# Squares, query halves, search rounds and the router's input in the head loop of a sparse attention block, placed anew

## The chip, the cores and the metric

One core of a Trainium2 chip runs one program. The metric is the device time of one execution in microseconds (us), the median of several runs. The engines are TensorE (PE, its weight loads PEld), VectorE (DVE), ScalarE (ACT), GpSimd (POOL) and SyncE (SP), which here only issues DMAs.

## The reference, cut to what matters

A trunk of two layers on 1024 tokens of width 1024: a convolution module, a mixture of experts, a sparse attention, a mixture of experts, and a final norm. The change is in the sparse attention and in what it hands to the last mixture of experts:

```python
# per block of 128 tokens
score = where(admissible, sum_heads(relu(qi . ki) * wi), -inf)
_, idx = lax.top_k(score, 256)                 # 256 keys per token
p = softmax(where(valid, q . k[idx] * HEAD_DIM ** -0.5, -inf))
h = h + (p @ v[idx]) @ w_out                   # 16 heads of 64, 4 kv heads
# the router of the experts, on the normed rows
t = rms_norm(h, ffn_norm_g)                    # h * rsqrt(mean(h*h) + eps) * g
g_logits = t @ w_group + b_group               # 4 groups
e_logits = t @ w_router + b_router             # 32 experts, 8 in a group
# best group, its two best experts, softmax weights
```

## The kernel before, in words

The program runs four blocks one after the other with a barrier between them: convolution, experts, attention, experts. The attention block projects the tokens, scores the keys, and then runs the **head loop**, around which the whole change lies.

The 1024 tokens are 8 tiles of 128 rows (`T = 8`), with 16 heads (`H = 16`). A step `s` of the loop is one head of one tile: tile `s // 16`, head `s % 16`; `NS` is 128. Tile `i` sees `128 * (i + 1)` keys, so steps get longer from tile to tile. The loop is written once for each engine, with the same count of steps, and each engine executes its list in order. Semaphores tie them together. In step `s`:

- TensorE: query-key products of step s + 2 (L1267, in two parts, high and low half of K, into one of two PSUM buffers), transposes of the probabilities of s (`turn`, L1276), probabilities times V of s - 1 (L1286).
- VectorE: `masked` (L1514) of s + 2: products plus bias into the probabilities' buffer, with the row's minimum; then search rounds, see below.
- ScalarE: copy of the transposed probabilities out of PSUM (L1109, one PSUM buffer, so the next transposes wait for it), then Exp of s + 2 (L1104).

Work on the tile just finished is hung into fixed steps of the next tile, by lags. At step 0 VectorE divides the head outputs by the sums (L1553, L1556); at step 1 TensorE transposes them; at step 3 (`WO_LAG`) TensorE multiplies them with `w_out` (L1296, 32 instructions), and VectorE adds the residual and writes the rows `h` (L1523, `output`). At step 5 (`SQ_LAG`) ScalarE squares and sums the rows (L1136) and makes the high half of the next tile's queries (`q_to_high`, L1078 and L1079); GpSimd then makes the low half (L967) and SP shifts both in place by DMA. At 6 VectorE takes the mean (L1530), at 7 ScalarE the root (L1129), at 8 VectorE the normed rows (L1534, L1540), which SP stores to DRAM (L894) for the experts' gather; at 10 TensorE transposes the normed rows, at 12 it multiplies them with the router's weights (L1307, 16 instructions), and VectorE copies the logits (L1546).

The top 256 keys of tiles 2 to 7 are **searched** on VectorE. Tiles 2, 3 and 4 take 32 rounds of MAX8 and MATCH_REPLACE8 each (L1491, L1494); 64 of these run before the loop, the 32 of tile 4 in it. Tiles 5, 6 and 7 (`BITS`) find a threshold by bisection before the loop and need 7 last pieces each in it (`finish_bits`, L1463 to L1481). The function `spread` deals these rounds to the steps in proportion to the time that `step_of_pe` leaves over `step_of_dve`, two linear guesses of a step's length in each engine, with 1500 added for the projection's step. By it, tile 0 has rounds in steps 6 and 15; tiles 1, 2 and 3 have 9, 11 and 10 rounds of tile 4's search, 5, 6 and 5 of them in step 3; the pieces have 2 or 3 in step 3 and the others in single steps.

After the loop VectorE chooses the experts for all tiles at once (`choose_experts`, L165 to L179; it is the function that the convolution block also uses, there for 4, 2 and 2 tiles), from constants that GpSimd makes after the last addition (`front_constants`). The tiles for the choice (`Front`) lie in the ring of weight buffers. The barrier and the last expert block follow.

The order of SP's queue in tile i: wait for the addition of tile i - 2, load the residual rows of tile i, shift the low query halves of tile i, store the normed rows of tile i - 2.

## Time and profile before

| what | before |
|---|---|
| median of 3 runs | 2560.6 us (2558.37 to 2561.74) |
| the profiled execution, its own time | 2558.63 us |
| its span, first to last instruction | 2556.6 us |
| TensorE busy | 2283.2 us, 89% of the span |
| VectorE busy | 1899.5 us, 74% |
| ScalarE busy | 1616.4 us, 63% |
| GpSimd busy | 389.0 us, 15% |
| mean granted TensorE clock | 0.939 |

Times in the rows further down count from the span's start. The head loop lies between 1397 and 1870 us, the choice of the experts ends at 1890.6. An instruction's idle time is that of its engine just before it; the name behind the arrow is what ended it. The granted clock is 1.00 for 2.4 GHz and 0.50 for 1.2 GHz.

### The profile page before, as it was taken

What the parts mean: (1) busy time and instruction counts of PE and PEld (TensorE: products, weight loads), DVE (VectorE), ACT (ScalarE), POOL (GpSimd) and SP (SyncE); (2) the same over time, 40 slices, a digit from 0 to 9 for tenths busy, and PEclk for the clock granted to TensorE, in tenths of its full rate; (3) what the DMA queues carried; (4) which work ended last, traced back from release to release, by engine and by line L of the source; (5) the groups of instructions that cost most, each with busy time, mean ns of one, the idle gap of its engine ahead of it and who ended that gap; (6) DMA issues with size and microseconds to landing.
All of it is one profiled execution on the core that took longest, in us unless ns stands there. A gap on an engine that the chain in (4) does not pass through costs nothing. (4 is left out here: it accounts for less than half of the span.)

```text
span 2556.6 us, 30515 instructions
## 1 busy us (share of the span) xinstructions
PE 2283.2 (89%) x10330; PEld 1689.8 (66%) x10330; DVE 1899.5 (74%) x2488; ACT 1616.4 (63%) x2137; POOL 389.0 (15%) x328
## 2 busy tenths in 40 slices
PE   7999597699999999579999889999949999999991
PEld 4444186488888888455545666788727888888881
DVE  5999853799999988555778465444248999999885
ACT  2454551588888887414888444556417888888872
POOL 0888600100000000200322000000000000000002
PEclk9999798799999999789999699999969999999995
DMA  9200000999999999660002100000049999999995
GB/s 311 86 0 1 11 33 35 363 401 398 400 399 400 400 401 400 231 219 1 1 5 98 33 26 25 26 26 26 9 153 377 399 399 400 399 401 399 402 346 214
DMA packets 230373, 553.08 MB, mean 216 GB/s; under 512 B 15417, under 2 KB 31873, under 8 KB 230048
## 3 DMA queue, kind: packets, MB, share of 16 engines
q1 hardware_dynamic: 213632, 500.30, 52.2%
q0 software_dynamic: 13824, 50.34, 5.1%
q10 hardware_dynamic: 2832, 1.34, 0.2%
q8 instruction: 49, 0.80, 0.1%
q14 instruction: 36, 0.29, 0.0%
HBM read 497.42 MB, written 58.20 MB: 217 GB/s over the span
## 5 line engine op out<-in xcount | busy, mean ns | idle before, releaser
L2056 DVE TENSOR_TENSOR m_ring_low<-ring,m_hw 128x1024 fp32r<-128x1024 f32 x768 | 910.9, 1223 | 80.5 <-ACT m_hw L1790 75.2
L1790 ACT ACTIVATE m_hw<-ring 128x1024 fp32r<-128x1024 f32 x768 | 796.6, 1059 | 198.0 <-PE ps L93 142.9
L91 PE MATMUL ps<-m_hw,m_xhl 128*128 128x512 f32 x1024 | 411.7, 402 | 8.4 <-DVE m_xhl L2072 8.4
L93 PE MATMUL ps<-m_hw,m_xhl 128*128 128x512 f32 x1024 | 406.1, 397 | 0.0
L92 PE MATMUL ps<-m_ring_low,m_xhl 128*128 128x512 f32 x1024 | 405.2, 396 | 0.0
L1749 POOL DMA_INDIRECT m_xg<-hr_dram,m_toku x64 | 69.7, 1090 | 1187.1 <-PE ps L1893 990.6
L463 PE MATMUL ps<-c_hnT,ring 128*128 128x512 f32 x512 | 224.0, 598 | 5.6 <-DMA ring<-in_conv_w_in_dram 4.3
L91 PEld LDWEIGHTS ps<-m_hw,m_xhl 128*128 128x128 f32 x1024 | 193.9, 189 | 52.5 <-DVE m_xhl L2072 9.6
L1109 ACT ACTIVATE ring<-ps 128x1024 f32<-128x1024 f32 (+7 forms) x144 | 99.2, 689 | 201.2 <-PE ps L1276 200.5
L93 PEld LDWEIGHTS ps<-m_hw,m_xhl 128*128 128x128 f32 x1024 | 193.9, 189 | 45.9
L92 PEld LDWEIGHTS ps<-m_ring_low,m_xhl 128*128 128x128 f32 x1024 | 194.1, 190 | 43.6
L91 PE MATMUL ps<-m_hw,m_hhl 128*128 128x512 f32 x512 | 208.1, 406 | 7.0 <-DVE m_ring_low L2056 7.0
L597 DVE SCALAR_TENSOR_TENSOR ps<-c_upad,c_taps,ps 128x1024 f32<-128x1024 f32 x156 | 201.2, 1290 | 5.2
L93 PE MATMUL ps<-m_hw,m_hhl 128*128 128x512 f32 x512 | 203.5, 398 | 0.0
L92 PE MATMUL ps<-m_ring_low,m_hhl 128*128 128x512 f32 x512 | 203.1, 397 | 0.0
L1514 DVE CUSTOM_DVE_ANT_0 ring<-ps,a_bias 128x128 f32<-128x128 f32 (+7 forms) x128 | 96.1, 756 | 138.5 <-PE ps L1267 130.7
L463 PEld LDWEIGHTS ps<-c_hnT,ring 128*128 128x128 f32 x512 | 97.8, 192 | 127.5 <-issue 125.9
L303 POOL TENSOR_TENSOR c_cT<-c_cT,ring 128x1024 f32<-128x1024 f32 x67 | 158.3, 2362 | 73.5 <-ACT ring L355 64.5
L1286 PE MATMUL ps<-a_V,ring 128*128 128x64 f32 x1152 | 151.9, 280 | 4.1 <-DVE ring L1556 4.1
L1174 PE MATMUL ps<-ring 128*128 128x512 f32 x352 | 153.3, 592 | 0.0
L1286 PEld LDWEIGHTS ps<-a_V,ring 128*128 128x128 f32 x1152 | 149.2, 203 | 5.4 <-issue 5.4
L1276 PE MATMUL ps<-ident,ring 128*128 128x128 f32 x704 | 112.3, 293 | 35.5 <-ACT ring L1109 28.0
(294 smaller groups left out, 3422.6 us busy)
## 6 DMA issues: line engine op xcount, KB each, us to landing
ring<-in_moe_w_gate_dram SPq DMA_DIRECT2D x64, 2048.0 KB, 16.7
ring<-in_moe_w_up_dram SPq DMA_DIRECT2D x64, 2048.0 KB, 17.1
ring<-in_moe_w_down_dram SPq DMA_DIRECT2D x64, 2048.0 KB, 15.9
y_dram<-m_y SPq DMA_DIRECT2D x64, 512.0 KB, 14.4
ring<-in_conv_w_in_dram SPq DMA_DIRECT2D x16, 512.0 KB, 7.5
hr_dram<-ring SPq DMA_DIRECT2D x16, 512.0 KB, 2.7
ring<-in_attn_w_in_dram SPq DMA_DIRECT2D x4, 2048.0 KB, 25.3
y_dram<-in_x_dram SPq DMA_DIRECT2D x15, 512.0 KB, 19.8
```

The costliest lines, as they stand in the source:

```text
L91: pe.matmul(out, a_high, b_high, start=start, stop=False)
L92: pe.matmul(out, a_high, b_low, start=False, stop=False)
L93: return pe.matmul(out, a_low, b_high, start=False, stop=stop)
L303: pool.tensor_tensor(part[f], part[f], tapped[n % 2], ALU.add).then_inc(part_step, 1)
L463: last = pe.matmul(ps[:, banks(n)[s], :], w_in[:, f, s, k, :], hnT[:, k, half * HALF:(half + 1) * HALF], start=(k == 0), stop=(k == KT - 1))
L597: before = mark(dve.scalar_tensor_tensor(acc, src, taps[:, f, j:j + 1], acc, ALU.mult, ALU.add))
L1109: act.activation(dst, ps[:, 4:6, :].rearrange("p b (j q) -> p (b j) q", q=P)[:, 0:dst.shape[1], :], ACT.Copy).then_inc(t_copied, 1)
L1174: last = pe.matmul(ps[:, bank, 0:n], hnT[:, k, i * P:(i + 1) * P], w[:, k, 0:n], start=(k == 0), stop=(k == KT - 1))
L1276: last = pe.transpose(ps[:, 4 + j // 4, (j % 4) * P:(j % 4 + 1) * P], src[:, j * P:(j + 1) * P], ident[:, :])
L1286: last = pe.matmul(ps[:, 6 + hd // 8, (hd % 8) * HD:(hd % 8 + 1) * HD], probsT[s % 2][:, j, :], V[:, j, n * HD:(n + 1) * HD], start=(j == ...
L1790: act.activation(hw[:, at % AHEAD, :], src, ACT.Copy).then_inc(high, 1)
L2056: dve.tensor_tensor(lowp(u, q), raw(u, q), hw[:, at % AHEAD, :].bitcast(F32), ALU.subtract).then_inc(low, 1)
```

## The change

- `to_norm`: for tiles 0 to 5 Square, mean, root and norm move from steps 5 to 8 of the next tile to step 3 of the tile after the next, for tiles 6 and 7 they keep their lags. `q_to_high` moves from step 5 to step 3.
- The transposes for the router read the rows `h` and not the normed rows, at step 6 and not 10; the router follows at step 8 and not 12. The gains of the norm are multiplied into the router's weights once, on VectorE in step 19 (tile 1, step 3), and the logits are multiplied with the rows' reciprocal root ahead of the choice.
- `place` takes the place of `spread`: rounds of tile 4's search 8 in step 3 of tile 1, 7 each in step 3 of tiles 2 and 3, the ten others on every second step from step 5 of tile 2 on; the seven pieces of tiles 5, 6 and 7 all in step 3 of the tile before.
- The experts of tiles 0 to 6 are chosen on VectorE in step 3 after the last tile, ahead of the last addition; those of tile 7 at the end.
- `front_constants` waits for the query products of tile 6 and not for the last addition; the attention block's `Front` lies elsewhere in the ring.

```diff
...
 
 
 
-    def __init__(self, g):
-        at = [SLOT]
+    def __init__(self, g, first, with_inputs):
+        at = [first]
 
         def take(*shape):
             n = 1
...
             at[0] += n
             return g.ring[:, at[0] - n:at[0]]
 
-        self.gains = take(D)
-        self.wr = take(KT, NR).rearrange("p (k n) -> p k n", k=KT)
-        self.rbias = take(NR)
+        if with_inputs:
+            self.gains = take(D)
+            self.wr = take(KT, NR).rearrange("p (k n) -> p k n", k=KT)
+            self.rbias = take(NR)
         self.lg = take(T, NR).rearrange("p (t n) -> p t n", t=T)
         self.em = take(T, NE).rearrange("p (t n) -> p t n", t=T)
         self.tmp = take(T, NE).rearrange("p (t n) -> p t n", t=T)
...
         self.ohb = take(T, NE // 2).bitcast(BF16).rearrange("p (t n) -> p t n", t=T)
         self.ones_b = take(P // 2).bitcast(BF16); self.tri_b = take(P // 2).bitcast(BF16)
         self.iota_b = take(P // 2).bitcast(BF16); self.tile_b = take(T // 2).bitcast(BF16)
-        assert at[0] <= SLOT + WU
+        assert at[0] <= (SLOT + WU if with_inputs else first + 2 * S)
 
 
 def front_constants(pool, fr, made):
...
         def sem(name):
             return g.semaphore(nc, "c_" + name)
 
-        h, ring, ps, ident, vecs, fr = g.h, g.ring, g.ps, g.ident, g.vecs, g.front
+        h, ring, ps, ident, vecs, fr = g.h, g.ring, g.ps, g.ident, g.vecs, g.front[0]
         PAD = CW - 1
         w_in = ring[:, 0:2 * KT * D].rearrange("p (f s k n) -> p f s k n", f=KT, s=2, k=KT)
         w_out = ring[:, 2 * KT * D:3 * KT * D].rearrange("p (k n) -> p k n", k=KT)
...
         def sem(name):
             return g.semaphore(nc, "a_" + name)
 
-        h, ring, ps, ident, vecs, fr = g.h, g.ring, g.ps, g.ident, g.vecs, g.front
+        h, ring, ps, ident, vecs, fr = g.h, g.ring, g.ps, g.ident, g.vecs, g.front[1]
         gcol = vecs[:, V_MIX + KT:V_MIX + 2 * KT]
         h_dram = nc.dram_tensor("h_dram", [S, D], F32, kind="Internal").ap()
         CH = KT * HALF
...
         q_high = sem("q_high"); q_lowed = sem("q_lowed"); q_shifted = [sem(f"q_shifted{n}") for n in range(2)]
         qk_done = sem("qk_done"); qk_used = sem("qk_used"); exp_done = sem("exp_done")
         p_turned = sem("p_turned"); t_copied = sem("t_copied"); pv_done = sem("pv_done")
-        route_loaded = sem("route_loaded"); f_meaned = sem("f_meaned"); f_rooted = sem("f_rooted"); f_ready = sem("f_ready"); f_stored = sem("f_stored")
+        route_loaded = sem("route_loaded"); route_scaled = sem("route_scaled"); f_meaned = sem("f_meaned"); f_rooted = sem("f_rooted"); f_ready = sem("f_ready"); f_stored = sem("f_stored")
         fr_made = sem("fr_made"); chosen = sem("chosen")
         o_ready = sem("o_ready"); resid_loaded = [sem(f"resid_loaded{n}") for n in range(2)]
 
...
 
         NS = T * H
         WO_LAG = 3
-        SQ_LAG, MEAN_LAG, ROOT_LAG, NORM_LAG, TURN_LAG, ROUTE_LAG = 5, 6, 7, 8, 10, 12
+        SQ_LAG, MEAN_LAG, ROOT_LAG, NORM_LAG, TURN_LAG, ROUTE_LAG = 5, 6, 7, 8, 6, 8
         END = NS + ROUTE_LAG + 1
 
         def finished(s, lag):
 
             return s // H - 1 if s >= H and s % H == lag else None
+
+        def to_norm(s, lag):
+
+            if s >= 2 * H and s % H == WO_LAG and s < NS:
+                return s // H - 2
+            i = finished(s, lag)
+            return i if i is not None and i >= T - 2 else None
+        NS_BEFORE_LAST = H * (T - 1) - 1
         qk_order, t_order = [("qk", 0), ("qk", 1)], []
         for s in range(END):
             if s + 2 < NS:
...
         assert sum(KV_PASSES) + sum(Q_PASSES) == len(passes)
 
 
-        def step_of_pe(s):
-
-            return 51 * (s // H + 1) + 10 + {WO_LAG: 1500, TURN_LAG: 104, ROUTE_LAG: 187}.get(s % H if s >= H else None, 0)
-
-        def step_of_dve(s):
-
-            return 15 * (s // H + 1) + 20 + {0: 145, WO_LAG: 122, MEAN_LAG: 25, NORM_LAG: 150, ROUTE_LAG: 20}.get(s % H if s >= H else None, 0)
-
-        def spread():
+        def place():
 
             plan = [[] for _ in range(NS)]
-            for i in range(2, T):
-                todo = [(at, r) for at, r in rounds[EARLY:] if at == i]
-                first = 0 if i == 4 else H * (i - 1) - 4
-                steps = range(first, H * i - 4)
-                room = sum(max(step_of_pe(s) - step_of_dve(s), 10) for s in steps)
-                n, given = 0, 0
-                for s in steps:
-                    given += max(step_of_pe(s) - step_of_dve(s), 10)
-                    while n < len(todo) and (n + 0.5) * room < given * len(todo):
-                        plan[s].append(todo[n])
-                        n += 1
-                assert n == len(todo)
+            four = [e for e in rounds[EARLY:] if e[0] not in BITS]
+            for n, at in ((8, H + WO_LAG), (7, 2 * H + WO_LAG), (7, 3 * H + WO_LAG)):
+                plan[at] += four[:n]
+                four = four[n:]
+                for s in range(at + 2, at + H - 1, 2):
+                    if at > H + WO_LAG and four and s < 4 * H - 4:
+                        plan[s].append(four.pop(0))
+            assert not four
+            for i in reversed(BITS):
+                plan[H * (i - 1) + WO_LAG] += [e for e in rounds if e[0] == i]
             return plan
 
-        plan = spread()
+        plan = place()
 
         def head(s):
             i, hd = s // H, s % H
...
                     pool.wait_ge(q_lowed, 2 * (i - 3) + 2)
             for i in range(2, T):
                 q_to_low(i)
-            pool.wait_ge(qk_used, qk_no[("wo", T - 1)] + 1)
+            pool.wait_ge(q_lowed, 2 * T)
+            pool.wait_ge(qk_done, qk_no[("qk", NS_BEFORE_LAST)] + 1)
             front_constants(pool, fr, fr_made)
 
         @block.scalar
...
                     copy_turned(("hn", finished(s, TURN_LAG)), f_hnT)
                 if s + 2 < NS:
                     exps(s + 2)
-                i = finished(s, ROOT_LAG)
+                if s >= H and s < NS - H and s % H == WO_LAG:
+                    q_to_high(s // H + 1)
+                i = to_norm(s, SQ_LAG)
+                if i is not None:
+                    act.wait_ge(qk_used, qk_no[("wo", i)] + 1)
+                    if i >= 1:
+                        act.wait_ge(f_stored, 16 * i)
+                    act.activation(f_hr, h[:, i, :], ACT.Square, accum_out=ssum[:, i:i + 1]).then_inc(squared, 1)
+                i = to_norm(s, ROOT_LAG)
                 if i is not None:
                     act.wait_ge(f_meaned, i + 1)
                     act.activation(rms[:, i:i + 1], ssum[:, i:i + 1], ACT.Sqrt).then_inc(f_rooted, 1)
-                if s >= H and s % H == SQ_LAG:
-                    i = s // H - 1
-                    act.wait_ge(qk_used, qk_no[("wo", i)] + 1)
-                    if i >= 1:
-                        act.wait_ge(f_stored, 16 * i)
-                        act.wait_ge(p_turned, t_no[("hn", i - 1)] + 1)
-                    act.activation(f_hr, h[:, i, :], ACT.Square, accum_out=ssum[:, i:i + 1]).then_inc(squared, 1)
-                if s >= H and s < NS - H and s % H == SQ_LAG:
-                    q_to_high(s // H + 1)
 
         @block.tensor
         def _(pe):
...
                     output(s // H - 1)
                 i = finished(s, TURN_LAG)
                 if i is not None:
-                    pe.wait_ge(f_ready, i + 1)
-                    turn(("hn", i), f_hr, KT)
+                    pe.wait_ge(qk_used, qk_no[("wo", i)] + 1)
+                    turn(("hn", i), h[:, i, :], KT)
                 i = finished(s, ROUTE_LAG)
                 if i is not None:
                     if i == 0:
-                        pe.wait_ge(route_loaded, 16 * 5)
+                        pe.wait_ge(route_scaled, 1)
                     route(i)
 
         @block.vector
...
             def norm(i):
                 dve.wait_ge(f_rooted, i + 1)
                 chain(dve.reciprocal(rinv[:, i:i + 1], rms[:, i:i + 1]))
-                if i == 0:
-                    dve.wait_ge(route_loaded, 16 * 5)
-                else:
+                if i >= 1:
                     dve.wait_ge(f_stored, 16 * i)
-                    dve.wait_ge(p_turned, t_no[("hn", i - 1)] + 1)
                 dve.scalar_tensor_tensor(f_hr, h[:, i, :], rinv[:, i:i + 1], f_gains, ALU.mult, ALU.mult).then_inc(f_ready, 1)
 
             def logits(i):
...
                 no = qk_no[("rt", i)]
                 dve.wait_ge(qk_done, no + 1)
                 dve.tensor_copy(f_lg[:, i, :], ps[:, 2 * (no % 2), 0:NR]).then_inc(qk_used, 1)
+
+            def choose(t0, t1):
+                n = t1 - t0
+                dve.wait_ge(fr_made, FRONT_CONSTANTS)
+                dve.wait_ge(qk_used, qk_no[("rt", t1 - 1)] + 1)
+                chain(dve.tensor_tensor(f_lg[:, t0:t1, :], f_lg[:, t0:t1, :], rinv[:, t0:t1].unsqueeze(2).to_broadcast([P, n, NR]), ALU.mult))
+                choose_experts(dve, fr, f_lg[:, t0:t1, :], f_rbias, t0, t1, chain, chosen)
 
             for s in range(END):
                 if s >= H and s % H == 0:
...
                                       rinvs[:, :].unsqueeze(2).to_broadcast([P, H, HD]), ALU.mult).then_inc(o_ready, 1)
                 if s + 2 < NS:
                     masked(s + 2)
-                if s < NS:
-                    for i, r in plan[s]:
-                        search(i, r)
+                todo = plan[s] if s < NS else []
+                for i, r in todo[:len(todo) // 2]:
+                    search(i, r)
+                if s == H + WO_LAG:
+                    dve.wait_ge(route_loaded, 16 * 5)
+                    dve.tensor_tensor(f_wr, f_wr, vecs[:, V_FFN + KT:V_FFN + 2 * KT].unsqueeze(2).to_broadcast([P, KT, NR]),
+                                      ALU.mult).then_inc(route_scaled, 1)
+                if s % H == WO_LAG and to_norm(s, MEAN_LAG) is not None:
+                    mean(to_norm(s, MEAN_LAG))
+                for i, r in todo[len(todo) // 2:]:
+                    search(i, r)
+                if s % H == WO_LAG and to_norm(s, NORM_LAG) is not None:
+                    norm(to_norm(s, NORM_LAG))
+                if s == NS + WO_LAG:
+                    choose(0, T - 1)
                 if s >= H and s % H == WO_LAG:
                     output(s // H - 1)
-                if finished(s, MEAN_LAG) is not None:
-                    mean(finished(s, MEAN_LAG))
-                if finished(s, NORM_LAG) is not None:
-                    norm(finished(s, NORM_LAG))
+                if s % H != WO_LAG and to_norm(s, MEAN_LAG) is not None:
+                    mean(to_norm(s, MEAN_LAG))
+                if s % H != WO_LAG and to_norm(s, NORM_LAG) is not None:
+                    norm(to_norm(s, NORM_LAG))
                 if finished(s, ROUTE_LAG) is not None:
                     logits(finished(s, ROUTE_LAG))
-            dve.wait_ge(qk_used, qk_no[("rt", T - 1)] + 1)
-            dve.wait_ge(fr_made, FRONT_CONSTANTS)
-            choose_experts(dve, fr, f_lg, f_rbias, 0, T, chain, chosen)
+            choose(T - 1, T)
 
 def moe_block(nc, g, layer, after):
 
...
         def sem(name):
             return g.semaphore(nc, pre + name)
 
-        h, ring, ps, ident, fr = g.h, g.ring, g.ps, g.ident, g.front
+        h, ring, ps, ident, fr = g.h, g.ring, g.ps, g.ident, g.front[layer]
         hr_dram = g.hr_dram[layer]
         y_dram = g.y_dram
 
...
     g.ps = ctx.enter_context(nc.psum_tensor("ps", [P, 8, HALF], F32))
     g.wts = ctx.enter_context(nc.sbuf_tensor("wts", [P, 2, T], F32))
     g.slotu = ctx.enter_context(nc.sbuf_tensor("slotu", [P, 2 * T], U32))
-    g.front = Front(g)
+    g.front = [Front(g, SLOT, True), Front(g, SLOT + KT * S, False)]
     g.hr_dram = [nc.dram_tensor(f"hr_dram{layer}", [S, D], F32, kind="Internal").ap() for layer in range(2)]
     g.y_dram = nc.dram_tensor("y_dram", [NBLK * P, D], F32, kind="Internal").ap()
```

## Rows read from the trace of the kernel before

**Rows 1.** Busy time by engine, last tile; us, PE, PEld, DVE, ACT, POOL, PEclk, DMA

```profile
1764.00:1845.00 81.00, 79.31 (x539) 67.33 (x539) 23.77 (x39) 42.12 (x58) 0.00 (x0) 0.98 0.02 7
```

**Rows 2.** TensorE's waits, 1413 to 1850: who and whom, us, times, longest

```profile
PE ps L1276 <- ACT ring L1109: 28.0, 31, 3.1
```

**Rows 3.** Timeline, TensorE: start, us, instruction, idle time before and who ended it

```profile
1447.84 0.41 PE L1276 MATMUL ps<-ident,ring 128*128 128x128 f32 x2 [2.85 <-ACT ring L1109]
...
1499.97 0.46 PE L1276 MATMUL ps<-ident,ring 128*128 128x128 f32 x2 [2.52 <-ACT ring L1109]
...
1553.33 0.41 PE L1276 MATMUL ps<-ident,ring 128*128 128x128 f32 x2 [3.12 <-ACT ring L1109]
...
1610.33 0.41 PE L1276 MATMUL ps<-ident,ring 128*128 128x128 f32 x2 [1.44 <-ACT ring L1109]
...
1672.33 0.41 PE L1276 MATMUL ps<-ident,ring 128*128 128x128 f32 x2 [1.12 <-ACT ring L1109]
...
1739.87 0.30 PE L1276 MATMUL ps<-ident,ring 128*128 128x128 f32 x1 [0.70 <-ACT ring L1109]
```

**Rows 4.** Timeline, ScalarE, heads 5 to 7 of tile 1

```profile
1444.14 1.04 ACT L1136 ACTIVATE ring<-h 128x1024 f32<-128x1024 f32 x1
...
1446.23 1.05 ACT L1079 ACTIVATE a_Q_hl<-h 64x1024 fp32r<-64x1024 f32 x1
...
1449.23 1.28 ACT L1129 ACT_TABLE_LOAD   x1
```

**Rows 5.** Busy time by engine and granted clock, tiles 1 and 2; columns as rows 1

```profile
1449.00:1466.80 17.80, 16.34 (x74) 15.42 (x74) 8.27 (x22) 9.12 (x24) 3.06 (x2) 0.50 0.22 60
1500.20:1503.60 3.40, 3.40 (x18) 3.30 (x16) 0.75 (x4) 2.95 (x8) 3.33 (x2) 0.50 0.00 0
1503.60:1524.00 20.40, 16.94 (x131) 15.31 (x131) 15.20 (x34) 13.08 (x30) 0.58 (x1) 1.00 0.19 53
```

**Rows 6.** Timeline, TensorE, line 1307, one tile's router products

```profile
1460.67 3.57 PE L1307 MATMUL ps<-a_w_ki,ring 128*128 128x36 f32 x16
...
1836.42 1.93 PE L1307 MATMUL ps<-a_w_ki,ring 128*128 128x36 f32 x16
```

**Rows 7.** Timeline, VectorE, ends of tile 0 and of tile 2's projection

```profile
1415.20 0.82 DVE L1491 MAX8 a_max<-a_score 128x8 f32<-128x640 f32 x1
...
1416.98 0.25 DVE L1553 RECIPROCAL a_rinvs<-a_rsum 128x16 f32<-128x16 f32 x1
...
1478.06 0.56 DVE L1514 CUSTOM_DVE_ANT_0 ring<-ps,a_bias 128x384 f32<-128x384 f32 x1 [1.84 <-PE ps L1267]
...
1492.85 1.23 DVE L1523 TENSOR_TENSOR h<-ps,ring 128x1024 f32<-128x1024 f32 x1 [3.65 <-issue]
```

**Rows 8.** Groups by line and form, 1290 to 1760: xcount | busy us, mean ns

```profile
L1477 DVE TENSOR_TENSOR_SCAN a_score<-a_score 128x1024 f32<-128x1024 f32 x1 | 2.3, 2286 | 0.0
...
L1479 DVE SCALAR_TENSOR_TENSOR a_bias<-a_score,a_st,a_bias 128x896 bf16<-128x896 f32 x1 | 2.6, 2600 | 0.0
...
L967 POOL TENSOR_TENSOR a_q_low<-h,a_Q_hl 64x1024 fp32r<-64x1024 f32 x16 | 39.3, 2456 | 320.4 <-ACT a_Q_hl L1079 319.6
```

**Rows 9.** Timeline, all engines, end of the attention block

```profile
1869.73 1.23 DVE L1523 TENSOR_TENSOR h<-ps,ring 128x1024 f32<-128x1024 f32 x1 [19.20 <-PE ps L1296]
...
1873.88 1.28 DVE L1540 SCALAR_TENSOR_TENSOR ring<-h,a_rinv,a_junk 128x1024 f32<-128x1024 f32 x1
...
1875.22 1.97 PE L1276 MATMUL ps<-ident,ring 128*128 128x128 f32 x8 [5.53 <-DVE ring L1540]
...
1882.33 0.46 DVE L165 TENSOR_TENSOR ring<-a_kiwi,a_tmp 128x288 f32<-128x288 f32 x1
...
1890.12 0.43 DVE L179 TENSOR_TENSOR ring<-ring 128x256 bf16<-128x256 f32 x1
```

**Rows 10.** Timeline, VectorE, the choice for two tiles in the convolution block

```profile
439.59 0.23 DVE L165 TENSOR_TENSOR ring<-ps,ring 128x72 f32<-128x72 f32 x1 [8.48 <-PE ps L504]
...
444.21 0.23 DVE L179 TENSOR_TENSOR ring<-ring 128x64 bf16<-128x64 f32 x1
```

## The prediction

> **What bounds the kernel now.** Three views, in this order. The page's slices put the attention block between the two expert blocks; nothing else is touched, so I cut its head loop into stretches by tile. In the last tile TensorE is busy 79.3 of 81 us [rows 1]: there the loop runs at TensorE's pace, and only a shorter TensorE wait gives time. The chain of TensorE's waits from 1413 to 1850 then says what it waits for: nearly all is `transpose` of the probabilities (L1276) waiting for ScalarE's copy out of PSUM (L1109), 28.0 us in 31 waits [rows 2]. Six of these are one per tile, at the head after ScalarE has done its step 5: 2.85, 2.52, 3.12, 1.44, 1.12 and 0.70 us, 11.75 us in all [rows 3]. The reader is to see in rows 4 why: Square of the finished tile, then the two halves of the next queries (1.04 and 1.05 us each), back to back, between two copies; and then a table load of 1.28 us for the root, which has to be undone by one as long for Exp. Last the granted clock: after the stall of tile 1 TensorE runs 17.8 us at 1.2 GHz (0.50), after that of tile 2 3.4 us, and after that of tile 3 as long; from 1503.6 to 1524 it stands at 2.4 GHz (1.00) [rows 5].
>
> **The change, part by part.**
>
> *Two search rounds leave tile 0.* A round (MAX8 and MATCH_REPLACE8 on 640 keys) takes VectorE 1.78 us: one starts at 1415.20, and the reciprocal that divides the first tile's output waits behind it until 1416.98 [rows 7]. The steps of tile 0 last about 1 us, so a round is not hidden. One blocks the masking of step 8, one that reciprocal. Bounds 0 and 3.6 us; each round lies partly beside TensorE's own work, so I take 1.3.
>
> *Squares, query halves and roots go to step 3*, beside the output projection. There ScalarE is given 1.2 + 2.1 us, the root and both loads 2.8 us: 6.1 us of work, under a projection of some 14 us. The six stalls of rows 3 have no cause left: 11.75 us, of which tiles 1, 2 and 3 hold 8.5 and tiles 4 to 6 3.3. GpSimd's low halves (2.46 us, twice a tile [rows 8]), the shifts on SP's queue and the residual load keep their order; the halves are needed eleven steps later, so their starting 5 us sooner costs nothing. The store of a normed tile is put off by a tile's time and lands under the next heads. If the cover were gone (ScalarE late at step 4), the same 6 us would show once per tile.
> The trace has the Sqrt running right behind its load of 1.28 us [rows 4]. The Trainium skill, ScalarE: Activation LUTs, "What ACT_TABLE_LOAD costs", gives 2.66 us for a switch with its drain; by that, ScalarE would carry 8.8 us under the projection instead of 6.1, still less than it lasts, and the sum would stay.
>
> *The clock behind the stall of tile 1.* From 1449 to 1466.8 TensorE is busy 16.34 us at 1.2 GHz, ScalarE 9.12 [rows 5]. The router's 16 products show the factor: 3.57 us there, 1.93 us at 2.4 GHz [rows 6]. At the full clock TensorE's work is 8.2 us, but ScalarE's exponent and copy pace the steps, and two transposes-and-copy pauses stay; I put the stretch at 11 us, a gain of 6.8. Bounds: 0 (the clock falls all the same) and 9. I take the upper part because the stretch from 1503.6 held 2.4 GHz with TensorE busy 16.9 of 20.4 us [rows 5], and the new tile 1 is no idler: it has no search round outside its projection. Tiles 2 and 3 lose their 3.4 us at half clock each, worth up to 1.7, taken as 1.5 and 1.2 together with the smaller table-load waits.
>
> *Search rounds.* Tile 1's projection takes 8 rounds, 14.2 us, those of tiles 2 and 3 seven each, 12.5 us, plus a norm (1.3, reciprocal and mean 0.4): 14.2. VectorE is free there for about as long: in tile 2 the masking ahead of the projection starts at 1478.06 and takes 0.56 us, and the output's addition starts at 1492.85, after 3.65 us of idleness behind its rounds of today [rows 7]. That leaves 14.2 us. So it fits without slack, and semaphores cost some tenths on top: minus 0.5 for tiles 2 and 3. Ten rounds stay beside heads, seven of them on every second step from tile 2 on: two steps hold 1.78 us and two maskings of 0.56, 2.9 us, where TensorE needs as much: the 16.9 us that it is busy from 1503.6 on [rows 5], less 3.8 for 16 transposes and a router, over about nine steps. Nothing is over for a round that falls just ahead of a masking, until the transposes of the router give slack: minus 1.0 in tile 2, 0.3 in tile 3.
> The seven pieces of tiles 5, 6, 7 now run together: the scan 2.29 us, the longest [rows 8], five passes no longer than the norm's 1.28 [rows 9], small ones: about 10 us at tile 7, and 11.6 with a norm, in the same 14 to 15 us.
>
> *Router on rows without norm.* Transposes and router move four steps earlier and cost the same; one multiplication of the router's weights (0.5 us, under a projection) makes VectorE wait for five loads in tile 1, in front of that tile's last rounds and addition, and TensorE's first router wait for it; the loads are issued before tile 0 is half done. In the middle of the loop: nothing.
>
> *The end.* Now: output added 1869.73 to 1870.96; TensorE waits 5.53 us for the norm and transposes in 1.97; copy, router and logits take until L165 starts at 1882.33; the choice of eight tiles ends at 1890.55, 8.2 us [rows 9]. After: transposes from 1871.0 beside Square, which ends at 1872.1; copy, router and logits as now, 5.14 us, to 1877.2; root and norm run beside them (the norm, pushed back 1.1 us by the copy, ends at 1876.3). Then one multiplication and the choice of one tile: the same instructions on two tiles take 4.85 us from 439.59 to 444.44 [rows 10], so 4.7 with the multiplication, to 1881.9. The other seven tiles are chosen where VectorE is idle for 19.2 us, from 1850.5 on [rows 9], and need some 8.5. This puts two waits ahead of the last addition in VectorE's queue, for GpSimd's constants and for the router of tile 6; both are over some 30 us and more before, and 10 us of the idleness are left. Gain 8.7; 7.4 if the transposes run at 1.2 GHz, 9.5 if the router is at 2.4. The ten constants on GpSimd leave the end too, but they lay beside the norm: nothing.
>
> **Sum.** 1.3 + 8.5 + 3.3 + 6.8 + 1.5 + 1.2 − 0.5 − 1.3 + 8.7 = 29.5 us. The profiled execution has 2558.63 (span 2556.6, 2.0 around it), so 2529.1; the median of the runs shown lies 2.0 above that execution, so 2531.1. A difference under 0.2%, 5 us, can't be told from none.
>
> **Rivals.**
> (a) *The clock falls in tile 1 anyway.* For: its steps are short, TensorE waits at the copies, and today the clock stays at 0.50 to the end of the tile. Against: the stretch from 1503.6. Then 6.8 us are missing: 2538.
> (b) *VectorE is late for the additions.* GpSimd's subtraction now runs beside the pieces. The trace has such a meeting: a two-input pass of 896 keys took 2.60 us [rows 8], where the norm, two inputs of 1024, takes 1.28 [rows 9]. The price is at most two GpSimd instructions, 4.9 us, per tile: 11.6 + 4.9 against 14.5 is 2.0 us late with tile 7's pieces, about 1 with tile 6's, 0 with tile 5's; with 1 us more in tiles 1 to 3, 4 us: 2535.
> The Trainium skill, SBUF — State Buffer, the reading of its diagram, says that VectorE with two SBUF inputs and GpSimd exclude each other for a whole instruction; the trace agrees (2.60 us), and the rounds, with one input, are free of it by the same rule.
> (c) *The stalls only move.* Removing ScalarE's work at step 5 uncovers another wait (the rounds' or the transposes' copy), so that the middle gives nothing and just tile 0 and the end do: 10 us, 2550. Against: rows 3 name ScalarE each time, and TensorE is near full in the last tile, which has no query halves.
> (d) *Slower: TensorE stays at 1.2 GHz through tiles 2 and 3 behind their projections.* Place: the heads beside which the remaining rounds run, where VectorE paces TensorE. Price: the stretch from 1503.6 alone holds 16.9 us of TensorE's busy time, 13 us more once copies no longer hide in it; tile 3, a third longer per step, 16 more. What then is left of the gains is 1.3 + 3.3 + 8.7 − 0.5 = 12.8; 29 − 12.8 is 16 us slower, 2577. It decides from about 13 us of full-clock work that falls to half. Against: the clock is full there now, with more stalls than after.
>
> **Chances.** Forecast with its own spread (2524 to 2535): 0.62. (a) 0.16, (b) 0.07, (c) 0.06, (d) 0.03, better than 2524 0.06. The range takes in (a), (b) and the end's upper bound: 2523 to 2541. Faster 0.94: all but (d) and the poor half of (c); same 0.03; slower 0.03.
>
> **What would show it.** Right: no wait over 0.5 us for ScalarE at step 7 of a tile other than the one behind the new transposes; both table loads inside each projection's stretch; granted clock 1.00 from tile 1's projection to tile 2; the last addition followed by 12 us to the end of the choice, not 21. Wrong: idle time of TensorE behind a projection put down to VectorE's addition, or 0.50 in tile 1, 2 or 3 after it, or the choice of seven tiles ending after the last projection.

## The result, and the profile after

The changed kernel takes 2520.7 us, median of 4 runs (2520.5 to 2521.6); the kernel before, with one more run beside it, 2561.2 (2558.4 to 2562.7). The ratio is 0.984, 95% interval 0.983 to 0.985: faster, by 40.4 us where 29.5 were forecast, and 2 us below the range. The profiled execution took 2520.67 us, with a span of 2518.6, 38.0 less than before. A part of the 40.4 is the kernel before of these runs: in three later groups of runs, on other chips, it takes 2557.3, 2557.1 and 2557.7 us, and beside the last of these the changed kernel takes 2521.4, which is 36.4 less.

Where the 38.0 us came from, by the starts of the first masking in a tile, of the last addition, and of the expert block's first VectorE instruction. A projection, and the addition behind it, is named here by the tile in whose steps it stands, so the projection of tile 1 makes the output of tile 0:

| stretch, us | before | after | less |
|---|---|---|---|
| tile 0 | 15.6 | 15.0 | 0.6 |
| tile 1 | 53.0 | 40.8 | 12.2 |
| tile 2 | 49.6 | 47.3 | 2.3 |
| tile 3 | 55.3 | 50.2 | 5.1 |
| tiles 4, 5, 6 | 59.1, 64.1, 70.6 | 57.0, 62.8, 69.6 | 4.4 |
| tile 7, to the last addition | 104.2 | 103.2 | 1.0 |
| last addition to the experts | 22.0 | 12.5 | 9.5 |
| last expert block | 664.9 | 661.9 | 3.0 |

TensorE's waits in the loop, the view of rows 2, in the kernel after (who waited, for whom: us in total, times, longest):

```profile
PE ps L1275 <- ACT ring L1109: 15.8, 23, 1.4
PE ps L1285 <- DVE ring L1559: 3.2, 5, 0.8
...
PE ps L1266 <- DVE h L1522: 1.4, 1, 1.4
```

The wait for ScalarE's copy has fallen from 28.0 to 15.8 us. The six stalls of rows 3 are gone; behind the new transposes of step 6 the wait for their copy shows instead, as it did at step 11 before. The third row has grown: VectorE's addition behind the projection of tile 1 comes late, and TensorE waits 1.4 us for it where the longest such wait was 0.5 before. The timeline of VectorE there and of TensorE's next products:

```profile
1435.34 0.81 DVE L1493 MATCH_REPLACE8 a_score<-a_max,a_score 128x640 f32<-128x640 f32 x1
...
1436.38 0.68 PE L1266 MATMUL ps<-a_K_high,a_Q_hl 128*128 128x256 f32 x1
...
1437.96 1.22 DVE L1522 TENSOR_TENSOR h<-ps,ring 128x1024 f32<-128x1024 f32 x1
...
1439.24 0.39 PE L1266 MATMUL ps<-a_K_high,a_Q_hl 128*128 128x256 f32 x1 [1.45 <-DVE h L1522]
```

The projection ends at about 1436.9, the last of eight rounds at 1437.93.

ScalarE's part of the move, beside the projection of tile 2, and where the table of Exp comes back:

```profile
1466.96 1.04 ACT L1078 ACTIVATE a_Q_hl<-h 64x1024 fp32r<-64x1024 f32 x1
1468.01 1.05 ACT L1079 ACTIVATE a_Q_hl<-h 64x1024 fp32r<-64x1024 f32 x1
1469.09 1.06 ACT L1133 ACTIVATE ring<-h 128x1024 f32<-128x1024 f32 x1
...
1470.26 1.28 ACT L1137 ACT_TABLE_LOAD   x1
...
1482.13 0.49 ACT L1109 ACTIVATE ring<-ps 128x384 f32<-128x384 f32 x1 [10.38 <-PE ps L1275]
1482.63 1.28 ACT L1104 ACT_TABLE_LOAD   x1
```

Halves, Square and root stand one behind the other under the projection. The second table load does not: it starts at 1482.63, behind the copy of step 4, and the next Exp follows at 1483.93.

The granted clock in the stretches that matter (columns as rows 1; before, at the start of tile 1, then after):

```profile
1418.30:1428.50 10.20, 8.93 (x31) 7.08 (x32) 4.70 (x15) 4.12 (x12) 0.00 (x0) 0.50 0.01 2
2496.90:2503.70 6.80, 5.32 (x13) 4.19 (x14) 4.63 (x4) 2.91 (x4) 0.00 (x0) 0.50 0.12 48
```

```profile
1416.80:1440.60 23.80, 19.95 (x81) 11.49 (x79) 18.89 (x40) 7.55 (x19) 4.71 (x2) 1.00 0.03 6
1440.70:1454.00 13.30, 12.52 (x89) 11.51 (x89) 3.64 (x17) 7.99 (x26) 0.00 (x0) 0.87 0.28 71
1741.00:1825.00 84.00, 80.53 (x565) 68.63 (x563) 26.80 (x45) 46.09 (x62) 0.00 (x0) 1.00 0.03 13
2461.60:2468.40 6.80, 5.34 (x23) 4.40 (x24) 4.63 (x4) 2.89 (x4) 0.00 (x0) 1.00 0.12 48
```

The 10.2 us at 0.50 in which the kernel before entered tile 1's projection are gone. Of the slow stretch behind its stall [rows 5], 3.4 us stand here just behind the addition (the 0.87 of the second row) and 6.8 at the start of tile 2, from 1461.1. The heads of tile 7 have none, where before 3.4 us stood from 1780.1. In the last expert block the same products ran at 0.50 before and at 1.00 after. The end of the block, against rows 9:

```profile
1844.28 1.23 DVE L1522 TENSOR_TENSOR h<-ps,ring 128x1024 f32<-128x1024 f32 x1 [11.22 <-PE ps L1295]
...
1845.56 1.09 PE L1275 MATMUL ps<-ident,h 128*128 128x128 f32 x8 [1.32 <-DVE h L1522]
...
1847.92 1.95 PE L1306 MATMUL ps<-a_w_ki,ring 128*128 128x36 f32 x16 [1.26 <-ACT ring L1109]
...
1849.52 1.28 DVE L1536 SCALAR_TENSOR_TENSOR ring<-h,a_rinv,a_junk 128x1024 f32<-128x1024 f32 x1
...
1851.02 0.20 DVE L1548 TENSOR_TENSOR a_kiwi<-a_kiwi,a_rinv 128x36 f32<-128x36 f32 x1
...
1855.34 0.19 DVE L180 TENSOR_TENSOR ring<-ring 128x32 bf16<-128x32 f32 x1
```

TensorE waits 1.32 us for the addition instead of 5.53 for the norm, its router products run at 2.4 GHz (1.95 us), and the choice of one tile ends at 1855.53, 11.3 us behind the addition's start where it was 20.8. The choice of the other seven runs from 1824.96 to 1833.06 and leaves VectorE idle for 11.2 us.

### The profile page after: what moved, and what is told of

Same layout as the page of the kernel before. It is cut to its first block and busy times, and to the rows that moved or that the text cites. A ratio compares the mean times of both kernels' runs of the same rounds, so it can differ in the third digit from the quotient of the medians.

```text
span 2518.6 us, 30533 instructions
## 1 busy us (share of the span) xinstructions
PE 2264.2 (90%) x10330; PEld 1674.4 (66%) x10330; DVE 1913.3 (76%) x2510; ACT 1616.9 (64%) x2137; POOL 391.5 (16%) x328
## 5 line engine op out<-in xcount | busy, mean ns | idle before, releaser
L598 DVE SCALAR_TENSOR_TENSOR ps<-c_upad,c_taps,ps 128x1024 f32<-128x1024 f32 x156 | 201.2, 1290 | 5.2
L356 ACT ACTIVATE ring<-c_upad,c_taps 128x1024 f32<-128x1024 f32 x76 | 86.3, 1146 | 68.3 <-POOL c_cT L304 65.4
## 6 DMA issues: line engine op xcount, KB each, us to landing
y_dram<-m_y SPq DMA_DIRECT2D x64, 512.0 KB, 14.2
y_dram<-in_x_dram SPq DMA_DIRECT2D x15, 512.0 KB, 20.6
```

Of the source, the lines that this page charges most:

```text
L598: before = mark(dve.scalar_tensor_tensor(acc, src, taps[:, f, j:j + 1], acc, ALU.mult, ALU.add))
```

## The experiments

Twelve more kernels ran. All but the two named so start from the changed kernel; halves_filled adds to halves_at_5 and tuned_filled to tuned. The control is the changed kernel, unchanged. The ratio compares each kernel with the kernel before on the same chip, where that takes 2557.1 to 2557.7 us and not the 2561.2 of the first row, so kernels are to be compared by the ratio and not by the medians. The columns behind it are us of one profiled execution each. "Loop" is the time from the first masking of tile 1 to the last addition. In it, "at 1.2 GHz" is the length of the stretches with the granted clock at 0.50, and "waits" are TensorE's idle times over 0.1 us. "To experts" is the time from that addition to the last expert block, and "experts" that block.

| kernel | median us | ratio to before (95%) | loop | at 1.2 GHz | waits | to experts | experts |
|---|---|---|---|---|---|---|---|
| before | 2561.2 | | 455.9 | 52.3 | 35.7 | 22.0 | 664.9 |
| after | 2520.7 | 0.984 (0.983 to 0.985) | 431.0 | 24.0 | 23.5 | 12.5 | 661.9 |
| control | 2521.4 | 0.986 (0.984 to 0.988) | 430.9 | 27.2 | 22.4 | 12.5 | 661.7 |
| filler (from before) | 2555.1 | 0.999 (0.998 to 1.000) | 453.5 | 38.5 | 31.2 | 22.0 | 664.0 |
| place_alone (from before) | 2555.5 | 0.999 (0.998 to 1.000) | 454.6 | 56.3 | 33.6 | 22.0 | 663.8 |
| two_rounds | 2521.8 | 0.986 (0.985 to 0.988) | 431.9 | 31.7 | 22.0 | 12.5 | 662.1 |
| old_plan | 2522.9 | 0.987 (0.985 to 0.990) | 430.3 | 23.3 | 23.1 | 12.5 | 662.0 |
| choose_all | 2526.5 | 0.988 (0.987 to 0.990) | 429.8 | 22.7 | 22.9 | 16.7 | 663.4 |
| behind_norm | 2530.0 | 0.990 (0.988 to 0.991) | 433.3 | 32.3 | 22.6 | 18.4 | 662.2 |
| norm_at_5 | 2526.0 | 0.988 (0.986 to 0.990) | 437.8 | 41.0 | 23.7 | 12.5 | 662.2 |
| halves_at_5 | 2543.6 | 0.995 (0.993 to 0.997) | 447.6 | 49.5 | 29.6 | 12.5 | 663.5 |
| halves_filled | 2534.0 | 0.991 (0.989 to 0.993) | 443.8 | 32.3 | 28.3 | 12.5 | 662.7 |
| tuned | 2521.2 | 0.986 (0.984 to 0.988) | 425.2 | 10.3 | 23.7 | 12.2 | 663.3 |
| tuned_filled | 2520.8 | 0.985 (0.984 to 0.987) | 429.2 | 15.3 | 20.6 | 11.6 | 664.7 |

**filler.** Is the clock a loss of its own? TensorE is given work in the stall; what ScalarE does, and so the cause of the stall, stays.

```diff
+        FILLED = (H + 7, 2 * H + 7, 3 * H + 7)
...
+                if s in FILLED:
+                    spare_bank = 2 * (qk_no[("qk", s + 2)] % 2) + 1
+                    for _ in range(3):
+                        pe.matmul(ps[:, spare_bank, :], ident[:, :], w_out[:, 0, 0:HALF], start=True, stop=True)
                 if s < NS:
                     pe.wait_ge(exp_done, s + 1)
                     turn(("p", s), probs[s % 3], keys(s) // P)
```

> The kernel before, with three products of 512 columns put on TensorE in step 7 of tiles 1, 2 and 3, just ahead of the transposes that wait 2.85, 2.52 and 3.12 us for ScalarE; they write a PSUM bank that nothing reads, and their result is thrown away. The stall stays as it is for ScalarE; only TensorE does not idle in it. Theory of the clock: the granted clock stays at 1.00 behind the stall of tile 1, and the 17.8 us at 1.2 GHz from 1449 to 1466.8 shrink to 10 or 11, so the whole is 7 to 10 us shorter than before although work was added. Rival (the stall itself is the loss and the clock is a by-product worth little): no change, or up to 2 us longer where the three products outlast the wait.

Timeline of TensorE in the stall of tile 1, then the waits of the heads behind it, and the clock there:

```profile
1443.91 2.74 PE L1317 MATMUL ps<-ring,ident 128*128 128x512 f32 x6
1446.93 0.41 PE L1277 MATMUL ps<-ident,ring 128*128 128x128 f32 x2 [0.28 <-ACT ring L1110]
...
1450.24 0.41 PE L1277 MATMUL ps<-ident,ring 128*128 128x128 f32 x2 [1.18 <-ACT ring L1110]
...
1452.42 0.41 PE L1277 MATMUL ps<-ident,ring 128*128 128x128 f32 x2 [1.09 <-ACT ring L1110]
```

```profile
1449.00:1458.30 9.30, 5.59 (x46) 4.99 (x45) 6.33 (x14) 7.28 (x19) 2.22 (x1) 1.00 0.41 115
1458.30:1465.10 6.80, 6.80 (x32) 6.61 (x32) 2.10 (x8) 1.93 (x7) 0.00 (x0) 0.50 0.01 1
```

The products fill 2.74 us and leave 0.28 of the stall, and the clock holds 1.00 until 1458.3 where it had been 0.50 from 1449 on. The two kernels that keep the stall open, before and place_alone, both fall to 0.50 at 1449 for 20.5 us; the filled one does not. So the fall behind this stall followed from TensorE's idling, as far as one profile of filler can say. But behind its addition tile 1 takes 22.8 us, 2.7 less than 25.5 and not the 7 expected: at the full clock new waits for ScalarE stand open, 1.18 and 1.09 us at the table loads, where TensorE at 1.2 GHz had waited 0.43 and 0.24. So TensorE's waits in this stretch fell only from 4.8 to 4.5 us although 2.6 of the stall were filled. Over the whole kernel 2 us are left, with an interval that reaches 1.000: not told from none. The loop, 2.4 us shorter, is what the terms of the section on the prediction give: 5.9 less by the clock and 4.5 less in waits, and 8.2 more in which TensorE is busy with the products.

**place_alone** and **old_plan.** The new places of the search rounds alone (the diff), and everything of the change but them (the reverse edit, made in the changed kernel).

```diff
-        plan = spread()
+        plan = place()
```

> The kernel before with the new places of the search rounds alone; squares, roots, norms, query halves and router stay at their old steps. If a round costs its time wherever it stands beside a head of tile 0 or 1, the six that leave there give 4 to 6 us. If the stall in step 7 of tile 1 brings the clock to 1.2 GHz as before, TensorE's doubled time covers rounds, and their leaving gives 1 us in tile 0 and nothing in tile 1: 2 us or less in all, which would make the two parts of the change worth more together than one by one.

> The changed kernel with the old plan of search rounds (spread) and all else changed. The run with the filler gave back only 2.7 us of tile 1's time behind its addition (25.5 to 22.8) although the clock was full there, where the changed kernel takes 16.2: what is left must be the stall, the table loads and the four search rounds beside tile 1's heads. Theory that at the full clock rounds beside short heads show: tile 1 behind its addition takes 19 to 20 us, tile 0 its 15.6, the whole is 4 to 6 us longer than the changed kernel, 2526. Rival (rounds are hidden, the move of ScalarE's work is all): 1 us longer, 2522.

The first edit alone gives 1.3 us in the loop, and for the whole an interval that reaches 1.000; taking it out of the changed kernel costs nothing that shows: its loop is 430.3 us against 431.0 and 430.9, its median 2522.9 against 2520.7 and 2521.4 with runs from 2520.2 to 2530.9. My expectation that rounds beside short heads would show (19 to 20 us behind tile 1's addition) fell: it took 15.1. Neither plan is better by what these runs can tell; the rounds find room in either.

**halves_at_5** and **norm_at_5.** ScalarE's two parts put back one at a time.

```diff
-                if s >= H and s < NS - H and s % H == WO_LAG:
-                    q_to_high(s // H + 1)
...
+                if s >= H and s < NS - H and s % H == SQ_LAG:
+                    q_to_high(s // H + 1)
```

```diff
         def to_norm(s, lag):
-            if s >= 2 * H and s % H == WO_LAG and s < NS:
-                return s // H - 2
-            i = finished(s, lag)
-            return i if i is not None and i >= T - 2 else None
+            return finished(s, lag)
```

> The changed kernel with the query halves (2.1 us) back at step 5. The stall of TensorE at step 7 comes back without Square's share: about 1.8 us in tiles 1 to 3, 0.3 in tiles 4 to 6, 6 us in all, 2527, if the clock stays; if the stall of tile 1 takes the clock with it, up to 3 us more.

> The changed kernel with Square, mean, root and norm of every tile back at steps 5 to 8 of the next tile; the query halves stay beside the projection. ScalarE has 1.2 us at step 5 and 2.8 us of root and table loads at steps 7 and 8. Theory that each of ScalarE's pieces counts by what it exceeds a step: 1 to 2 us per tile in tiles 1 to 3, under 1 in tiles 4 to 6, 6 us in all, 2527. Rival (table loads were hidden): 2 us, 2523.

TensorE's waits in the one and the other, and the longest stretch at 1.2 GHz behind the projection of tile 1:

```profile
PE ps L1275 <- ACT ring L1109: 23.1, 27, 2.1
```

```profile
1491.20:1504.90 13.70, 13.08 (x59) 12.31 (x57) 5.61 (x14) 4.98 (x12) 3.39 (x2) 0.50 0.15 39
```

```profile
PE ps L1272 <- ACT ring L1106: 15.9, 22, 1.4
```

```profile
1440.20:1457.30 17.10, 15.93 (x75) 15.51 (x75) 4.39 (x16) 10.27 (x26) 0.00 (x0) 0.50 0.27 85
```

The halves lengthen the loop by 16.6 us, nearly three times the 6 that I expected with the clock unchanged: 6.1 in waits (the stalls are 2.10, 1.99, 1.87, 1.61, 1.18 and 0.59 us, in tiles 4 to 6 about as long as with Square before them), and 25.5 us more at 1.2 GHz. Not all is the edit's: 11.8 of the 25.5 stand at the start of tile 1, ahead of the first step that it touches, and by the end of that tile's projection 3.9 us of loop with them. That leaves it 12.7, of which 6.1 are waits and 5.9 the other 13.7 us at 1.2 GHz, priced by the factor of the section on the prediction. The window shown is the whole longest stretch, behind tile 2's stall of 1.99 us. Behind tile 1's stall of 2.10 us the clock stayed at 1.00, from 1429.7 to 1491.2: a stall of this length brings it down in one place and not in another.

Norms at step 5 add 0.2 us of waits (15.9 against 15.8 at the copy) and still the loop is 6.8 longer, with 17.0 us more at 1.2 GHz: the window shown begins behind tile 1's late addition. The size came out near the 6 expected, but by luck: the reason was not ScalarE's excess over a step, which would show as waits, but the clock.

**halves_filled.** The same products, two, against the clock in halves_at_5.

```diff
+                if s in (H + 7, 2 * H + 7, 3 * H + 7):
+                    spare_bank = 2 * (qk_no[("qk", s + 2)] % 2) + 1
+                    for _ in range(2):
+                        pe.matmul(ps[:, spare_bank, 0:512], ident[:, :], w_out[:, 0, 0:512], start=True, stop=True)
```

> The run with the query halves back at step 5, with two products of 512 columns in the stall of step 7 in tiles 1, 2 and 3 (a bank that nothing reads). ScalarE's work and the wait for it stay, TensorE does not idle. So far the loop follows TensorE's waits plus some 0.4 us for each us at 1.2 GHz: the stretches of 13.7, 3.4 and 3.4 us in tiles 2 and 3 should go, and with them 5 to 9 us of the 16.6 that the run lost in the loop. Rival (the clock follows something else than the stall, or costs nothing): the loop stays at 462 to 463 us.

The stretches at 1.2 GHz went from 49.5 to 32.3 us and the loop from 447.6 to 443.8, although 12 product instructions, in which TensorE is busy for 6.2 us, were added and did not fall into the stall (it stood one head earlier here, 2.10 us, unchanged). Both kernels have the same slow stretch at the start of tile 1, so the 17.2 us lie behind it. With the 6.2 us of added products they gave about 10 us gross. The net figure, 3.8, is short of the 5 expected, since I had counted on the products to fill the wait. The rival, no gain in the loop, fell (its 462 to 463 us count tile 0 too and are 447.6 as the table counts). The two medians lie 9.6 us apart, more than the loop explains; 3 us of the difference between the profiled executions arise ahead of the head loop, in code that the edit does not touch.

**two_rounds.** Tile 0's two rounds put back, six in tile 1's projection.

```diff
+            plan[6].append(four.pop(0))
+            plan[15].append(four.pop(0))
-            for n, at in ((8, H + WO_LAG), (7, 2 * H + WO_LAG), (7, 3 * H + WO_LAG)):
+            for n, at in ((6, H + WO_LAG), (7, 2 * H + WO_LAG), (7, 3 * H + WO_LAG)):
```

> The changed kernel with the two search rounds of tile 0 put back in steps 6 and 15, six instead of eight in tile 1's projection. Theory that the rounds cost their own time alone: the loop is 1 us later at the start of tile 1, and 1.0 us of it is given back since VectorE is no longer late for the first addition (its addition started 1.0 us behind the projection's end), so about 2521, the same. Theory that they also shift the granted clock: the stretch at 1.2 GHz at the start of tile 1 (1418 to 1428 in the kernel before, absent in the changed one) comes back, the projection of tile 1 takes 15 us and not 14, and the whole is 2 to 3 us longer.

Half of each: tile 1's projection takes 15.2 us again and the clock is at 0.50 until 1426.3, as the second theory has it; but tile 2 has less of a slow stretch (3.4 us and not 6.8) and takes 45.7 us against 47.3, and the sum is the first theory's. The control, the changed kernel itself, shows that this can come without any edit: its projection of tile 1 also took 15.2 us, with 6.8 us at 1.2 GHz from 1420.0, and its tile 2 45.6.

> The changed kernel again, beside the next three on the same chip: 2520 to 2522. In ten profiles so far the last expert block lasted 661.9 to 664.9 us, the long ones with a stretch at 1.2 GHz ahead of its last products; here it may be either.

**choose_all** and **behind_norm.** The two parts of the end.

```diff
-                if s == NS + WO_LAG:
-                    choose(0, T - 1)
...
-            choose(T - 1, T)
+            choose(0, T)
```

```diff
-        SQ_LAG, MEAN_LAG, ROOT_LAG, NORM_LAG, TURN_LAG, ROUTE_LAG = 5, 6, 7, 8, 6, 8
+        SQ_LAG, MEAN_LAG, ROOT_LAG, NORM_LAG, TURN_LAG, ROUTE_LAG = 5, 6, 7, 8, 10, 12
...
+                    if i == T - 1:
+                        pe.wait_ge(f_ready, T)
                     turn(("hn", i), h[:, i, :], KT)
```

> The changed kernel with the experts of all eight tiles chosen at the end, none during the last projection. From the last addition to the end of the choice: 11.3 us in the changed kernel plus 4.1 (8.2 and 0.5 for the multiplication in place of 4.6), so 15.4 and 2525. If the early choice of seven tiles were not hidden today, the last addition would come earlier here; expected is no shift of it, since VectorE idled 11.2 us behind it.

> The changed kernel with the router's transposes and products back at steps 10 and 12, and the last tile's transposes waiting for its norm again. The rest is as changed. From the last addition to the start of the choice of the last tile: 12.4 us as in the kernel before (5.5 us wait, transposes, copy, router at 1.2 GHz) against 6.7, so the whole is 5 to 6 us longer, 2526. In the middle of the loop nothing, if moving the router by four steps is free; if the order of transposes matters for the clock, the stretches at 0.50 move.

From the addition to the experts 16.7 and 18.4 us against 12.5: 4.2 and 5.9 more, as expected; together 10.1, against the 9.5 by which the end of the changed kernel is shorter than before. The timeline of behind_norm from the addition on:

```profile
1845.37 1.23 DVE L1524 TENSOR_TENSOR h<-ps,ring 128x1024 f32<-128x1024 f32 x1 [11.06 <-PE ps L1295]
...
1850.91 1.94 PE L1275 MATMUL ps<-ident,h 128*128 128x128 f32 x8 [5.58 <-issue]
...
1854.12 3.60 PE L1306 MATMUL ps<-a_w_ki,ring 128*128 128x36 f32 x16 [1.26 <-ACT ring L1109]
...
1858.29 0.20 DVE L166 TENSOR_TENSOR ring<-a_kiwi,a_tmp 128x36 f32<-128x36 f32 x1
```

Transposes and router run at 1.2 GHz (1.94 and 3.60 us; the transposes took 1.97 in rows 9); without the wait both run at 2.4 GHz in the changed kernel (1.09 and 1.95 us).

**tuned** and **tuned_filled.** What the waits of the kernel after suggest.

```diff
+            plan[H + 5].append(four.pop(0))
-            for n, at in ((8, H + WO_LAG), (7, 2 * H + WO_LAG), (7, 3 * H + WO_LAG)):
+            for n, at in ((7, H + WO_LAG), (7, 2 * H + WO_LAG), (7, 3 * H + WO_LAG)):
...
+                if s == NS + 4:
+                    act.activation(rms[:, T - 1:T], ssum[:, T - 2:T - 1], ACT.Sqrt)
                 i = to_norm(s, SQ_LAG)
```

> The changed kernel with seven search rounds instead of eight in tile 1's projection, the eighth beside head 5 of tile 1, and with the root's table loaded under the last projection by a Sqrt whose result is overwritten. First edit: VectorE's addition in tile 1 starts at the projection's end and not 1.0 us later; the round beside the head costs up to 1.2 of it again. Second: the last norm ends before the router's products do, so the choice starts 0.9 us sooner, 11.6 us from addition to experts and not 12.5. In all 1 to 2 us shorter, 2519 to 2520, if the clock's stretches don't move.

Tuned_filled adds to tuned:

```diff
+                if s >= H - 1 and s < 4 * H and s % H in (15, 0, 1, 2) and s != 4 * H - 1:
+                    spare_bank = 2 * (qk_no[("qk", s + 2)] % 2) + 1
+                    for _ in range(2):
+                        pe.matmul(ps[:, spare_bank, 0:128], ident[:, :], V[:, 0, 0:128], start=True, stop=True)
```

> The kernel tuned as above, with two products of 128 columns more in steps 15, 0, 1 and 2 around the start of tiles 1, 2 and 3, where TensorE waits for the division of the outputs and for their copy. If they keep the clock up, the stretches at 1.2 GHz in tiles 1 to 3 (13.7 us in the changed kernel) go, worth up to 5 us, less about 2 us of filling that does not fall into waits: 2517 to 2519. If the clock doesn't care for so little work, 2 to 4 us longer than tuned.

Tuned ran 2521.2 us beside the control's 2521.4: the same. Its profiled execution took 2517.2, with the clock at 1.00 from 1417.9 to 1820.6, just ahead of the last projection, but the other three took 2521.1 to 2523.5. The addition of tile 1 is no longer late (0.1 us), and the end took 12.2 us because its router fell to 1.2 GHz (2.46 us); in tuned_filled, with the router at 1.95 us, it took the 11.6 expected. With the fillers tiles 1 to 3 have no slow stretch behind 1416.5, but in tuned they had none behind 1417.9 either, and the loop is 4.0 us longer than there. That the fillers keep the clock is not shown by this pair. No version beat the changed kernel by what can be told.

## Why the prediction was wrong

The direction, the order of the parts and most sizes held; the sum was 8.5 us short, 29.5 against the profiled 38.0, and the range was too narrow below. By the terms:

- **ScalarE's stalls**: forecast 11.75 us of TensorE's waits. The loop's waits fell by 12.2 (35.7 to 23.5), and halves_at_5 brings 6.1 of them back. This term was right.
- **The clock is the step that failed, as a term mis-sized.** I took one stretch, the 17.8 us behind tile 1's stall, for 6.8 us, and 2.7 for tiles 2 and 3, 9.5 in all, and nothing outside the loop. But of 52.3 us at 1.2 GHz in the loop 28.3 went, among them the 10.2 at the start of tile 1 and 3.4 in tile 7, of which the forecast had nothing. In the eleven profiles without filler the loop is, within 0.8 us, 397.0 us plus the waits plus 0.43 us for each us at 1.2 GHz (a least-squares fit, the waits' factor set to one; left free, it comes out at 1.11 and the clock's at 0.40). That gives the clock 12.2 us against my 9.5, an estimate, as no run has the clock changed alone. With the time in which TensorE is busy with the added products, the same sum gives the three filled kernels 453.0, 445.4 and 431.8 us, against 453.5, 443.8 and 429.2 measured: the products take back most or all of what filling gains in clock and waits. The stretches at the start of tile 1 come and go whatever the edit (6.8 us more in the control than in the first profile of the same kernel, some 11 more in six kernels with different edits), so nothing shows them to be the work of the change.
- **Search rounds**: forecast 1.8 us of loss in tiles 2 and 3. Old_plan has the loop neither longer nor shorter by what can be told (430.3): the loss was not there. The lack of slack was real, but only in tile 1, where I had not put it: 14.2 us of rounds and the multiplication, 0.8 where I had 0.5, against a projection that had become 1.3 us shorter by the clock. It cost 1.0 us.
- **Tile 0**: 0.6 us, forecast 1.3 with what the start of tile 1 gains. Two_rounds and old_plan lose the 0.6 again (15.6 us for tile 0) and place_alone has it (15.0), so it is the rounds'. What they bring at the start of tile 1 these runs do not part from the clock there.
- **The end**: forecast 8.7, measured 9.5, the upper bound that I had given, for the reason given with it: the router at 2.4 GHz. Choose_all and behind_norm bring it back in two parts.
- **The last expert block** gave 3.0 us where the forecast had nothing. No edit touches it. 2.4 us of it arise in the last expert, where 6.8 us at 1.2 GHz before stand against none after; over the fourteen profiles this block takes 661.7 to 662.2 us without such a stretch and 662.7 to 664.9 with one, the same code. So this too is the clock, in a place that the forecast had at nothing. Another 2.4 us lie in the profiled execution of before, which was 2.5 us quicker than its median, that of after 0.1. Together 5 us of the 11 missed are the spread of the kernel before and of this block.

In short, of the 8.5 us between 29.5 and 38.0 the clock has 2.7 in the loop and 3.0 in the last expert block, the search rounds' loss that did not come 1.8 and the end 0.8.

**The rivals.** (a) came in part: 10.2 us at 0.50 are left behind tile 1's projection, where before there were 20.5. (b) came true in place and not in price: the meeting of GpSimd with the pieces is there (below), and made one addition, that of tile 6, 0.3 us late. (c) and (d) fell. Each of my cases let the clock only withhold a gain. That it could give more than the stretches behind three stalls, in a loop that had 52 us at 1.2 GHz, had no case: the 0.06 for better than 2524 had no mechanism behind it.

**The signs named ahead.** Two signs of being wrong came. TensorE idled 1.45 us behind a projection for VectorE's addition; it is tile 1's, and the cause the missing slack, not (b). And the clock stood at 0.50 behind tile 1's projection and at the start of tile 2, so that it was not 1.00 from the one to the other. Of the signs of being right one more stayed out: only the root's table load lies beside the projection, and the load back to Exp stands behind it and leaves 0.52 us of wait at step 5 of tile 2. Three came as said: no long wait for ScalarE at step 7, last addition and choice in 11.3 us, and the other seven tiles chosen ahead.

## What to carry to other kernels

A stall of 2 or 3 us in TensorE's stream of short products can cost as much again, or more, through the clock: here 20.5 us at 1.2 GHz behind one stall, 3.4 behind the next two. So add up all stretches at 1.2 GHz near a change, price them by a factor fitted to your own profiles (0.43 here), and put the whole of it into the upper side of the range. Put ScalarE's and VectorE's long pieces of work beside TensorE's longest run of products. Do not count on idle products for TensorE: they kept the clock up in filler and halves_filled, but their own time left 2.4 and 3.8 us of it. A difference of 2 to 3 us between profiles of this kernel can be the clock alone, so compare stages, with a control, before explaining one.

## What the runs showed of the hardware

Three things I had not expected. First, the same program gives different clock histories: after and control differ by 1.7 us in tile 2 and 1.3 us in tile 1's projection, and yet their loops agree within 0.1 us.

Second, the meeting of VectorE and GpSimd on the pieces of tile 7, beside the projection of tile 6:

```profile
1695.55 2.65 DVE L1474 TENSOR_SCALAR a_score<-a_bias 128x1024 f32<-128x1024 bf16 x1
1698.24 4.32 DVE L1476 TENSOR_TENSOR_SCAN a_score<-a_score 128x1024 f32<-128x1024 f32 x1
...
1705.77 1.22 DVE L1522 TENSOR_TENSOR h<-ps,ring 128x1024 f32<-128x1024 f32 x1
```

```profile
1694.27 6.13 POOL L966 TENSOR_TENSOR a_q_low<-h,a_Q_hl 64x1024 fp32r<-64x1024 f32 x2 [59.27 <-ACT a_Q_hl L1079]
```

The comparison L1474 takes 2.65 us where the same line took 0.69 in the kernel before, and the scan 4.32 against 2.29 [rows 8]; GpSimd's two subtractions take 6.13 instead of the 4.8 of tile 1. L1474 has a single input in SBUF, and its 0.69 us for 1024 columns are about half of the 1.29 that the two-input pass ahead of it took in the kernel before. The Trainium skill, SBUF — State Buffer, "SBUF: two separate sides", counts an instruction in a fast mode that uses both ports among those that hold the ports shared with GpSimd, beside those with two inputs. The trace agrees by the 2.65 us, if those 0.69 us are that fast mode, which no row names; MAX8 and MATCH_REPLACE8 beside the same GpSimd work keep their 0.83 and 0.81 us in tile 1.

Third, work on ScalarE that costs TensorE next to no wait (norm_at_5, 0.2 us) can go with 17 us more at 1.2 GHz and 6.8 us of loop. Which of the short waits brings the clock down, and whether it is a wait at all, stays open.
